# Sums of squares for the later norms of a two-layer trunk: chunk additions in float32 on VectorE, then two matmuls

## The edit

For every norm but the first layer's mix norms and the two of the last span's output, ScalarE writes the squares in float32: chunk 0 into an accumulator, chunk m into one of two buffers in turn. VectorE adds chunks 1 to 7 to the accumulator, one operation (`sqa`) each, and then splits the sum into a bf16 copy and a bf16 remainder (`sqh`, two operations). TensorE sums over partitions with two matmuls by the ones, of the copy and of the remainder. A square of chunk m > 2 waits for the addition of chunk m - 2. The accumulator, both buffers and the two bf16 parts lie in the block's half of `nx`. In the list of steps an addition is emitted one call of `square_late` behind its square; the sum of ("ffn", k, 0) moves from behind `wo` group (1, 1) to behind (1, 3), that of ("ffn", k, 1) from behind the first gate group to ahead of the second up group, and the squares and additions that are left at the end of `dn` are emitted one unit ahead of the first "out" sum. The 46 sums concerned are 24 of "ffn" and 22 of "out".

```diff
@@ -94,6 +94,14 @@
 def slot_of(j, b):
 
     return (2 * j + b) % SLOTS
+
+
+TREE = 0
+
+
+def by_tree(e):
+
+    return e[0] != "mix" and e[1] >= TREE and e[:2] != ("out", NS * DEPTH * NSPAN - 1)
 
 
 def mm_ns(n, cols):
@@ -126,7 +134,7 @@
         self.lane_order = ["z", "n", "p"]
         self.now = self.credit = 0.0
         self.rate = 0.7
-        self.squares_due = []
+        self.squares_due, self.adds_due = [], []
         self.marks = {"q": "", "k": ""}
         self.lay_out()
         self.count()
@@ -407,8 +415,18 @@
 
     def square(self, e, b, m):
         self.emit(("sq", b, e, m))
+        if by_tree(e) and m:
+            self.adds_due.append(("sqa", b, e, m))
+
+    def add_squares(self):
+        while self.adds_due:
+            st = self.adds_due.pop(0)
+            self.emit(st)
+            if st[3] == KC - 1:
+                self.emit(("sqh",) + st[1:3])
 
     def square_late(self, e, b, m):
+        self.add_squares()
         while self.squares_due:
             self.square(*self.squares_due.pop(0))
         if b is not None:
@@ -680,7 +698,7 @@
         def job(b, m):
             self.group("wo", k, b, m)
             self.square_late(("ffn", k, b), b, m)
-            if b == 1 and m == 1:
+            if b == 1 and m == (3 if by_tree(("ffn", k)) else 1):
                 self.put("n", self.norm(("ffn", k, 0), 0), None, 3000.0)
 
         c = mm_ns(KC, BLK)
@@ -717,6 +735,11 @@
             gate_mm(0, 0)
             self.square_late(None, None, None)
             gate_out(0, 0)
+            if not by_tree(("ffn", k)):
+                second()
+            self.add_squares()
+
+        def second():
             self.put("n", self.norm(("ffn", k, 1), 1), None, 3000.0)
 
         out = [(0.0, lambda: (start(0), start(1), self.flush()))]
@@ -724,6 +747,9 @@
         for b in range(2):
             for c in range(4):
                 first += job(c, b)
+        if by_tree(("ffn", k)):
+            third = first[3]
+            first[3] = (third[0], lambda: (second(), third[1]()))
         out += [(c * 1.5, f, c) for c, f in [(mm_ns(2 * KC, BLK), late)] + first[1:8]] + [(0.0, self.flush)] + first[8:]
         for i in range(2, FC // 2):
             out.append((0.0, lambda i=i: start(i)))
@@ -764,10 +790,15 @@
 
             self.put("n", [(0.0, stores)], "n%d_%d" % (k, b))
 
+        def squared():
+            self.square_late(None, None, None)
+            self.add_squares()
+
+        sqs = [(0.0, squared)] if by_tree(("out", k)) else []
         nrm = [(mm_ns(KC, BLK), lambda b=b: norm(b)) for b in range(2)]
         u = self.u_units(k + 1) if AHEAD <= k + 1 < len(SPANS) else []
         if last:
-            return u[:3] + nrm[:1] + u[3:5] + nrm[1:] + u[5:]
+            return u[:2] + sqs + u[2:3] + nrm[:1] + u[3:5] + nrm[1:] + u[5:]
         tile = [(0.0, lambda: self.take(("lat", l + 1, 0), ("lat", s, l + 1, sp)))]
 
         def ready(b):
@@ -777,9 +808,9 @@
         u1, t1 = self.latents(s, l + 1, 2 * sp + 1, False)
         if k + 1 < AHEAD:
             y = self.later_units(k + 1)
-            return ([(0.0, lambda: self.load_gates(k + 1, 6, SLOTS))] + y[:1] + tile + y[1:7] + nrm[:1] + y[7:9] + nrm[1:] + y[9:]
+            return ([(0.0, lambda: self.load_gates(k + 1, 6, SLOTS))] + y[:1] + tile + y[1:5] + sqs + y[5:7] + nrm[:1] + y[7:9] + nrm[1:] + y[9:]
                     + ready(0) + u0 + t0 + ready(1) + u1 + t1 + [(0.0, self.flush)])
-        return (u[:1] + tile + u[1:3] + nrm[:1] + u[3:4] + nrm[1:] + u[4:] + ready(0) + u0 + t0 + ready(1) + u1 + t1
+        return (u[:1] + tile + u[1:2] + sqs + u[2:3] + nrm[:1] + u[3:4] + nrm[1:] + u[4:] + ready(0) + u0 + t0 + ready(1) + u1 + t1
                 + [(0.0, self.flush)])
 
     def merge(self, x, y):
@@ -996,6 +1027,9 @@
         early = reg[:, 0:KC * SPAN].rearrange("p (b c t) -> p b c t", b=2, c=KC)
         slots = ([hn32[:, i * SPAN:(i + 1) * SPAN] for i in range(4)] + [eab[0][:, :], eab[1][:, :]]
                  + [reg32[:, (6 + i) * SPAN:(7 + i) * SPAN] for i in range(5)])
+        nx32 = nx_t[:, :].bitcast(F32)
+        sq32 = [[nx32[:, (4 * b + i) * BLK:(4 * b + i + 1) * BLK] for i in range(3)] for b in range(2)]
+        sqhl = [[nx[:, b, 6 + i, :] for i in range(2)] for b in range(2)]
         sqq = [sbt("sqq%d" % i, [128, BLK], BF16) for i in range(3)]
         rq, rk = sg
         rt_t = sbt("rt", [32, 2 * BLK], F32)
@@ -1020,6 +1054,7 @@
         halo_done, scan_done, fix_done, pool_done = sem("halo_done"), sem("scan_done"), sem("fix_done"), sem("pool_done")
         merged_done = sem("merged_done")
 
+        sqa_done, sqh_done = sem("sqa_done"), sem("sqh_done")
         sq_done, zsq_done, rstd_done = sem("sq_done"), sem("zsq_done"), sem("rstd_done")
         rq_done, rk_done, ft_done = sem("rq_done"), sem("rk_done"), sem("ft_done")
 
@@ -1216,6 +1251,10 @@
                     pe.wait_ge(init_done, 1)
                     src = normed_at(e[1], 0, e[2]) if e[0] == "mix" else nx[:, b]
                     t0 = 0 if e[0] == "mix" else cut(e[1], b)
+                    if by_tree(e):
+                        pe.wait_ge(sqh_done, 2 * nth[("sqh", b, e)])
+                        chain(ps[:, t0:BLK], [(ones[:, :], x[:, t0:]) for x in sqhl[b]]).then_inc(ps_full[bank], 1)
+                        continue
                     chain(ps[:, t0:BLK], [(ones[:, :], src[:, m, t0:]) for m in range(KC)],
                           [(sq_done, nth[("sq", b, e, m)]) for m in range(KC)]).then_inc(ps_full[bank], 1)
                 elif kind == "z":
@@ -1365,6 +1404,11 @@
                     act.wait_ge(n_stored[b], 16 * stored[b])
                     dst, src = (normed_at(e[1], 0, e[2]), x_at(e[1], e[2])) if e[0] == "mix" else (nx[:, b], h[:, b])
                     t0 = 0 if e[0] == "mix" else cut(e[1], b)
+                    if by_tree(e):
+                        if m > 2:
+                            act.wait_ge(sqa_done, nth[("sqa", b, e, m - 2)])
+                        fn(sq32[b][1 + m % 2 if m else 0][:, t0:], src[:, m, t0:], AF.Square).then_inc(sq_done, 1)
+                        continue
                     fn(dst[:, m, t0:], src[:, m, t0:], AF.Square).then_inc(sq_done, 1)
                 elif kind in ("sum", "qn", "kn"):
                     if kind == "sum":
@@ -1500,6 +1544,22 @@
                         ins = tt(bp[:, qb * 4:qb * 4 + 4, o:o + 64], v[:, :, 0:64],
                                  rc[r][:, :].unsqueeze(2).broadcast_to([128, 4, 64]), ALU.mult)
                     ins.then_inc(ps_out[bank], 1)
+                elif kind == "sqa":
+                    _, b, e, m = st
+                    t0 = cut(e[1], b)
+                    dve.wait_ge(sq_done, nth[("sq", b, e, m)])
+                    if m > 1:
+                        dve.wait_ge(sqa_done, nth[("sqa", b, e, m - 1)])
+                    else:
+                        dve.wait_ge(sq_done, nth[("sq", b, e, 0)])
+                    tt(sq32[b][0][:, t0:], sq32[b][0][:, t0:], sq32[b][1 + m % 2][:, t0:], ALU.add).then_inc(sqa_done, 1)
+                elif kind == "sqh":
+                    _, b, e = st
+                    t0 = cut(e[1], b)
+                    dve.wait_ge(sqa_done, nth[("sqa", b, e, KC - 1)])
+                    copy(sqhl[b][0][:, t0:], sq32[b][0][:, t0:]).then_inc(sqh_done, 1)
+                    dve.wait_ge(sqh_done, 2 * nth[st] - 1)
+                    tt(sqhl[b][1][:, t0:], sq32[b][0][:, t0:], sqhl[b][0][:, t0:], ALU.subtract).then_inc(sqh_done, 1)
                 elif kind == "nrm":
                     _, b, e, c = st
                     if e[0] == "mix":
```

## The program it belongs to

```python
def rmsnorm(x, g):
    xf = x.astype(jnp.float32)
    y = xf * lax.rsqrt(jnp.mean(xf * xf, axis=-1, keepdims=True) + NORM_EPS)
    return (y * g.astype(jnp.float32)).astype(x.dtype)

# x (16, 2048, 1024); 16 meta tokens in front, so 2064 tokens; 2 layers; 16 heads; D_FF 2816
def hybrid_layer(h, ...):
    hn = rmsnorm(h, g_mix)                      # "mix" norm
    u, c_q, c_kv, k_rope, gate_a, gate_b = jnp.split(hn @ w_in, IN_OFFSETS, axis=-1)
    a = pool_mixer(u, pool_w, pool_scale)
    b = mla_attention(...)                      # from rmsnorm(c_q), rmsnorm(c_kv), rope
    h = h + (sigmoid(gate_a) * (a @ w_pa) + sigmoid(gate_b) * (b @ w_pb)) @ w_o
    hn = rmsnorm(h, g_ffn)                      # "ffn" norm
    return h + (silu(hn @ w_gate) * (hn @ w_up)) @ w_down

# after two layers: rmsnorm(h, final_norm_g)[:, 16:]
```

## The kernel as it stood

| | |
|---|---|
| time, median of 3 runs | 4446.2 us (4427.37 to 4614.98) |
| the profiled execution: its time, its span on the slowest core | 4428.28 us, 4426.6 us |
| spans of the 8 cores | 4390.0 to 4426.6 us |
| PE busy | 4224.0 us (95%) |
| PEld busy | 2827.5 us (64%) |
| DVE busy | 1919.3 us (43%) |
| ACT busy | 2249.8 us (51%) |
| POOL busy | 605.9 us (14%) |
| chain that ended last, by engine | PE 87%, DMA 3%, DVE 3%, ACT 3%, issue 3% |

### One profiled run, no edit

The page is one execution under the profiler, slowest core; times in us unless marked ns, Lnnn a source line. Parts: engine busy times, 40 slices in busy tenths (PEclk is TensorE's granted clock), DMA queues, the critical chain, the costliest instruction groups (busy, mean ns, idle before and its releaser), DMA issues.

```text
span 4426.6 us, 105890 instructions; the slowest of 8 cores (4390.0 to 4426.6 us)
## 1 busy us (share of the span) xinstructions
PE 4224.0 (95%) x36667; PEld 2827.5 (64%) x37176; DVE 1919.3 (43%) x4093; ACT 2249.8 (51%) x4907; POOL 605.9 (14%) x1582
## 2 busy tenths in 40 slices
PE   6899999999999999999999999999999999998998
PEld 3556666666666666666666666666666666665665
DVE  6744444254343444344344254344334434353443
ACT  5866755464464654555455465455455453132221
POOL 0122211111111110111111121111111110010100
PEclk8999999999999999999999999999999999999999
DMA  5355575675755655665565665565565567796775
GB/s 151 108 131 111 120 164 94 113 176 93 157 122 97 148 95 103 123 139 99 104 146 95 106 146 105 101 135 101 105 135 93 96 137 128 123 156 113 145 138 106
DMA packets 239962, 537.45 MB, mean 121 GB/s; under 512 B 158048, under 2 KB 158048, under 8 KB 209504
## 3 DMA queue, kind: packets, MB, share of 16 engines
q0 software_dynamic: 64416, 349.47, 45.9%
q1 hardware_dynamic: 175040, 181.18, 14.2%
HBM read 767.73 MB, written 82.41 MB: 192 GB/s over the span
## 4 chain that ended last, share of the span: by engine, by line
PE 87%; DMA 3%; DVE 3%; ACT 3%; issue 3%; another core or an unknown queue 0%; SPq 0%; POOL 0%; DVEq 0%; ACTq 0%; POOLq 0%
PE ps L1131 71%; PE ps L1183 8%; PE ps L1210 6%; DMA sb_wb<-wst 2%; ACT sb_pt L1321 1%; PE ps L1203 1%; ACT L1321 1%; PE ps L1162 1%; PE ps L1176 1%; DVE sb_act L1442 1%; DMA sb_act<-xB 0%; DVE sb_nx L1442 0%; DVE sb_h L1442 0%; ACT sb_sg L1321 0%; DVE sb_hn L1442 0%
## 5 line engine op out<-in xcount | busy, mean ns | idle before, releaser
L1131 PE MATMUL ps<-sb_hn,sb_wb 128*128 128x344 bf16 (+1 forms) x11712 | 1883.0, 309 | 51.6 <-DMA sb_wb<-wst 22.1
L1321 ACT ACTIVATE sb_pt<-ps 128x512 bf16<-128x512 f32 (+4 forms) x2624 | 1289.1, 532 | 804.7 <-PE ps L1183 555.7
L1131 PEld LDWEIGHTS ps<-sb_hn,sb_wb 128*128 128x128 bf16 x11712 | 1137.1, 98 | 620.2 <-issue 54.4
L1131 PE MATMUL ps<-sb_act,sb_wb 128*128 128x344 bf16 (+1 forms) x6720 | 1066.8, 310 | 27.5 <-DVE sb_act L1442 15.5
L1131 PEld LDWEIGHTS ps<-sb_act,sb_wb 128*128 128x128 bf16 x6720 | 654.3, 98 | 360.7 <-issue 36.4
L1183 PE MATMUL ps<-sb_qh,sb_kh 128*128 128x512 bf16 (+3 forms) x2179 | 711.8, 342 | 26.2 <-ACT sb_pt L1321 16.4
L1210 PEld LDWEIGHTS ps<-sb_vh,sb_pt 128*128 128x128 bf16 x8704 | 545.5, 98 | 224.0 <-issue 5.3
L1210 PE MATMUL ps<-sb_vh,sb_pt 128*128 128x65 bf16 x8704 | 665.5, 193 | 12.4 <-POOL sb_pt L1704 1.4
L1704 POOL TENSOR_SCALAR_AFFINE_SELECT sb_pt<-sb_pt 128x128 bf16<-128x128 bf16 (+1 forms) x1088 | 339.6, 322 | 1996.4 <-ACT sb_pt L1321 1988.1
L1442 DVE SCALAR_TENSOR_TENSOR sb_sg<-sb_sg,ps 128x344 f32<-128x344 f32 (+1 forms) x528 | 269.3, 510 | 652.6 <-ACT sb_sg L1321 652.2
L1321 ACT ACTIVATE sb_sg<-ps 128x344 f32<-128x344 f32 (+1 forms) x576 | 263.4, 457 | 560.7 <-PE ps L1131 556.6
(11 more groups left out here) (93 smaller groups left out, 2354.4 us busy)
## 6 DMA issues: line engine op xcount, KB each, us to landing
sb_wb<-wst POOLq DMA_DIRECT2D x182, 1024.0 KB, 9.3
sb_wb<-wst POOLq DMA_DIRECT2D x96, 704.0 KB, 7.4
sb_wb<-wst POOLq DMA_DIRECT2D x72, 768.0 KB, 7.8
sb_h<-xB SPq DMA_DIRECT2D x21, 1376.0 KB, 9.2
hS<-sb_h SPq DMA_DIRECT2D x12, 1376.0 KB, 11.7
sb_h<-hS SPq DMA_DIRECT2D x12, 1376.0 KB, 7.9
bS<-sb_bp SPq DMA_DIRECT2D x128, 128.0 KB, 3.9
outB<-sb_h SPq DMA_DIRECT2D x10, 1376.0 KB, 12.7
```

The lines of the kernel that those rows point to most:

```text
L1131: ins = pe.do.matmul(o, a, c, start=i == 0, stop=i == len(pairs) - 1)
L1321: return act.do.activation(out=o, in_=i, func=f, **kw)
```

## Expected

TensorE was taken as the bound: 46 us removed, about 10 us lost at a weight transfer and about 10 us of new VectorE waits, some 25 us less; likeliest 4412 us, range 4382 to 4450 us.

## Measured

The kernel now needs 1.4% more time.

The changed kernel took 4509.91 us (median of 4 runs, 4486.09 to 5164.67), the kernel before 4444.98 us (median of 4, 4427.37 to 4614.98). The ratio is 1.0144, with a 95% interval of 1.0107 to 1.0182: the change makes the kernel 1.4% slower.

The account below looks back on a forecast made before the run.

Parts of the forecast that it names:

- TensorE bounds the kernel, and the sums by ones lie on its path: Whole span: TensorE is busy for 95% and makes up 87% of the last-ending chain; sums by ones lie on it.
- Six of eight matmuls, 276 in all, are worth 46 us: In 46 sums, 276 matmuls at 0.167 us of TensorE time each go away, 46 us in all.
- VectorE gets at most 215 us of work and goes to about 48%: VectorE gets 46 x 9 operations at 0.52 us, at most 215 us; its load goes from 43% to about 48%.
- The additions that come in clumps during the projection `wo`: Second half of `wo`, last three spans: additions and later sums make normalized chunks late by some 3 to 5 us.
- In the nine spans that are woven between the tiles of attention: With attention woven in, groups lie further apart; waits were expected well under a microsecond for each norm.
- A weight transfer ends the wait in one place anyway: In `wo` of the last three spans, TensorE waits 10.10 us for weights anyway; about 10 us of gain is lost.
- The clock: The prediction's sum held no term for a change of TensorE's clock.
- The strongest way to the other side: VectorE's fixed order makes each of 46 norms hold TensorE 4 us, 184 us, giving 4584 us; over 2% slower: chance 0.05.

## Afterwards

### Why the prediction was wrong

The prediction was 4412 us in a range of 4382 to 4450, 0.8% faster; it came out at 4510 us, 1.4% slower. **The main cause: the sum of squares of the FFN norm is asked for two groups later and its additions stand among VectorE's norm steps, so the normalized chunks (`hn`) are late, and TensorE waits for them at the start of the FFN, for both blocks of tokens of each of the 12 spans.** These waits went from 7.3 to 46.2 us on a core near the median; together with a fall of TensorE's clock that cost another 24 us, they outweigh the 34 us that the removed matmuls gave back. These figures, and those of intervals below, are of core 3 in both kernels; they come from comparing, one by one, the time between neighbouring matmuls that both kernels issue.

- *TensorE bounds the kernel, and the sums by ones lie on its path.* Right. The intervals between matmuls that hold them became 34 us shorter.
- *Six of eight matmuls, 276 in all, are worth 46 us.* Too high. It divided the group's busy time by its count, 0.167 us. In a timeline of the kernel before the eight matmuls of one sum take 1.17 us from start to the next group's start (4000.68 to 4001.85), 0.146 us each, so 276 are 40 us; 4 us of new waits and a little lower clock in the same intervals are most of what takes it to 34.
- *VectorE gets at most 215 us of work and goes to about 48%.* Near enough: 173 us, 46%. An addition took 0.51 us, the bf16 copy 0.34 us. That VectorE isn't the bound as a whole and that the order of its work matters was seen too.
- *The additions that come in clumps during the projection `wo`, and the sum asked for two groups later, make the chunks late by 3 to 5 us in each of the last three spans.* The mechanism was right, the size too small: there the intervals with such waits grew by 20 us, 7 us for each span, against about 10 in all that the prediction counted. Block 0 waited 2.6 to 2.8 us in each, and block 1, whose norm the prediction doesn't treat apart, another 2.4 to 2.5 us. The 1.4 us that the prediction took as the time of a `wo` group was already VectorE's own pace; the eight matmuls of such a group take 1.17 us, so there was no slack.
- *In the nine spans that are woven between the tiles of attention, the waits are well under a microsecond for each norm.* This is the step that failed first: the sum has nothing for them. These spans have 18 of the 24 FFN norms, and they account for the rest of the 52 us by which the intervals with such waits grew, some 32 us or 1.8 us for each norm. Moving a sum two groups later takes that time away from the norm steps in every span. With every sum in its new place but squares in bf16 and eight matmuls as before, so no work for VectorE, the waits for `hn` were already 30.2 us and the kernel 0.5% slower (1.0014 to 1.0084). With six of the seven additions of each sum left out they stayed at 29.8 us. At the 24 FFN norms the places account for all that block 1 waits (15.5 us) and for 10 us of block 0's 23.6; the additions bring the other 13 us.
- *A weight transfer ends the wait in one place anyway and takes about 10 us of the gain.* Not borne out: the wait of 10.10 us that it rested on was one of the slowest core's. Core 2 of the same execution of the kernel before had no such wait in that place, and on core 3 no wait for a weight transfer was longer than 4.0 us.
- *The clock* was in no term of the sum; this is the second step that failed, a term put at nothing. From the mean granted clock of the cores near the median, (1 - 0.991) x 4411 = 40 us were lost before and (1 - 0.986) x 4466 = 63 us after. The Trainium skill says the same of the arithmetic, page "TensorE: Matmul & The Clock Gate", section "Terms": the penalty is the throttled time times the share of the clock that is withheld. Core 3 spent 69 us at 1.2 GHz before and 125 us after; half of the 55 us more is 28 us, near the 24 us by which the intervals at that clock and without a wait grew.
- *The strongest way to the other side* was that each of the 46 norms holds TensorE for 4 us, 4584 us in all. The side was right, but it took all norms alike: with only the 22 sums behind the last projection of a span given to VectorE, the time was 1.001 of that before (0.9977 to 1.0043) and the waits for `hn` those of before.

Put together: the terms (46 us less 10 and 10) gave a gain of 26 us, and core 3 lost 61. Of these 87 us, 32 are the waits in the woven spans, 24 the clock, 12 the gain that came out at 34 and not 46, 10 the waits in the last three spans beyond the 10 counted, and 16 the rest, mostly small waits for VectorE elsewhere; at weight transfers 3 us were lost, where 10 had been counted. The forecast of 4412 us lay 34 us under the median before, more than its terms give, since it leaned on the fastest run too.

Could the sums have stayed where they were? No: with all the additions on VectorE and every sum in its old place in the list TensorE waited 90.4 us for the two bf16 parts, 35 times, and the kernel was 2.2% slower (1.0178 to 1.0252). The chain of addition, copy and subtraction behind the last square has to be paid for, at the sum or behind it. The old form had almost none of it: in the timeline of the kernel before, the eight matmuls of a sum began at 4000.68, before ScalarE squared the last chunk (4000.83 to 4001.32), and ran without a gap; only the last one needs that square.

Open stays why the slowest core (4507.9 us) lay 40 us behind the median: it waited 71.6 us for weight transfers, once for 42.3 us. Single long waits of 47 and 33 us also stood on two cores of the kernel with the places alone, which has none of the additions, and one of 35 us on a core of the kernel with the sums behind the last projection alone, whose FFN is that of before; so they are no clear consequence of either. All of these, and the 10.10 us of before, lie in the FFN of the second of the last three spans, between 3980 and 4070 us. No run isolates them. Open is also how much of the additions' 13 us is their place in VectorE's order, and how much the two buffers that make a square wait for the addition two chunks earlier.

### What to carry to other kernels

Here the work that was taken from the bounding engine and given to one that is busy for less than half of the time was paid in latency, not in load: follow the result from its last input to its first reader, and count the groups that lie between them before and after. If a consumer has to move later in the list to hide that latency, everything behind it loses the same slack; price that move by itself, it can be tried without the rest. A reduction by matmuls that overlap with the making of their inputs leaves almost nothing behind the last input, and trading eight of them for two saved less here than the chain in their place cost. And look for the slack where the result is first read: a wait of 0.25 us there, as in the kernel before, says that there is none left.

### What the runs showed of the hardware

The clock fell after waits none of which was long. At the FFN start of the full change each wait lasts 0.18 to 1.22 us and one or a few matmuls stand between them; yet in each of the last three spans core 2 ran 10.2 us at 1.2 GHz within the 160 matmuls from the first of these waits on, and the kernel before none there. The waits for `hn` and the time at the lower clock did not grow in step: 7 us of such waits and 69 us at the lower clock before (core 3), 30 to 34 us and 75 to 83 us with the places alone (cores 3 and 5), 43 to 46 us and 121 to 125 us in the full change (cores 2 and 3). But TensorE's waits of every kind came to 126, 138 to 144 and 171 to 183 us on the same cores, so the runs don't show which of the waits the clock answered to.

The bf16 copy of 344 float32 columns took 0.34 us on VectorE where the subtraction of the same size took 0.52 us. The Trainium skill, page "VectorE: DVE Perf Modes", section "Mode 2×_2P — use both read ports for one tensor", says that a single-source operation from SBUF can read through both ports even in float32 while tensor_tensor can't; the trace agrees with the direction.
